# An encoder block in one kernel: the RMS norms split into a pass for the statistics and a pass that scales

## The chip, the cores and the metric

One Trainium2 chip. Each core runs the same program on its own element of the batch of 8, and the profile lists all eight cores. The metric is the device time of the slowest core, in microseconds, as the median of several executions.

## The reference

x is (8, 2048, 2048) in float32, one layer. What a core computes for its 2048 positions, cut to what matters:

```
h  = rms_norm(x, attn_norm)                # y = x * rsqrt(mean(x*x) + 1e-6) * g
proj = h @ w_in                            # 2048 x 10240
ya = windowed attention, yb = dilated attention, ga, gb = gates, all from proj
x  = x + (sigmoid(ga)*(ya @ w_branch_a) + sigmoid(gb)*(yb @ w_branch_b)) @ w_out
hf = rms_norm(x, ffn_norm)
x  = x + (gelu(dwconv3(hf @ w_ffn_gate)) * (hf @ w_ffn_up)) @ w_ffn_down
x  = x + sigmoid(rms_norm(x, ple_norm) @ w_ple_gate) * (p @ w_ple_proj)
return rms_norm(x, final_norm)
```

There are four RMS norms. Three feed a matmul, so their result is needed transposed, with the channels on the partitions.

## The kernel before

The order of work is written out by hand. Each operation is appended to the list of its engine (`T.add`), with the buffers it reads and writes; waits on semaphores are made from that. Each engine, and each DMA queue with it (SP's and POOL's), takes its list strictly in order. Weights are loaded by DMAs in POOL's queue, which also convert float32 to bf16; x, p and the stores are in SP's queue.

Stages: A1 makes hT, the normed and transposed x, in 16 tiles of 128 positions (line 368). A2 projects and attends, six units. B makes the gates, the branch projections and w_out, and stores the result in x1s in HBM. Then, for each half `th` of 1024 positions: load eight tiles of x1s into X1 and a ninth, the halo tile xh, which SP loads last; norm (lines 732 to 738) into hfT; barrier; MLP; barrier; norm for the embedding gate (line 837) into hfT; the gate's matmuls for eight blocks of w_pg and w_pp, whose loads are first in POOL's list of that stage (lines 844 and 846), two blocks ahead; the final norm (lines 865 to 880) and the store of the output; barrier.

`rmsnorm_tile` (line 325) does a whole tile: ACT squares it and sums along the row (the squares themselves go to the buffer xn and are overwritten), ACT takes Sqrt, VectorE the reciprocal `rs`, ACT multiplies the tile by `rs` into xn as bf16, PE makes 16 transposes into two PSUM banks, 6 and 7, and VectorE copies each bank out with a multiplication by the gain. `xts`, `xns`, `xn1s`, `xn3s` and `ost` have two buffers each (lines 351, 352, 723, 813, 822). In A1 the load of tile tt goes to `xts[tt % 2]` and so waits until tile tt-2 has been scaled.

The final norm needs no transposes. For each tile, with `ost[tt % 2]`:

```
ACT  Square of X1[tt] into ost[oi], sum into ss     (line 872)
ACT  Sqrt;  DVE  reciprocal rs                      (lines 874, 876)
DVE  ost[oi] = X1[tt] * rs * gB                     (line 877)
SP   store ost[oi]                                  (line 879)
```

Operations are recorded by helpers, so the profile shows the helper's line: L145 is any ACT activation (Square, Sqrt, Exp, Sigmoid), L177 ACT's multiplication by a per-row scalar, L157 a tensor-tensor operation, L165 scalar_tensor_tensor, L181 a reciprocal, L153 a transpose, L149 a matmul, L185 a DMA.

Of the kernel before, what the change touches and what calls it, by code (L numbers as in the profile page):

```python
# [10 lines left out]
BF16 = mybir.dt.bfloat16  # L11
AF = mybir.ActivationFunctionType
ALU = mybir.AluOpType

S = 2048
D = 2048
# [127 lines left out]
def I_act(out, in_, func, **kw):  # L144
    return lambda e: e.activation(out=out, in_=in_, func=func, **kw)  # L145
# [10 lines left out]
def I_tt(out, in0, in1, op):  # L156
    return lambda e: e.tensor_tensor(out=out, in0=in0, in1=in1, op=op)  # L157
# [6 lines left out]
def I_stt(out, in0, scalar, in1, op0, op1):  # L164
    return lambda e: e.scalar_tensor_tensor(out=out, in0=in0, scalar=scalar, in1=in1, op0=op0, op1=op1)  # L165


def I_copy(out, in_):
    return lambda e: e.tensor_copy(out=out, in_=in_)  # L169
# [6 lines left out]
def I_amul(out, in_, mul):  # L176
    return lambda e: e.mul(out=out, in_=in_, mul=mul)  # L177


def I_recip(out, in_):  # L180
    return lambda e: e.reciprocal(out=out, in_=in_)  # L181
# [39 lines left out]
def build_nc(stop_after=None):  # L221
# [29 lines left out]
    with ExitStack() as es:  # L251
# [42 lines left out]
        def prefetch_w(src2d, c0, ncols=128, nk=KC):  # L294
            preloaded[(id(src2d), c0)] = load_w_cols(src2d, c0, ncols, nk)
# [26 lines left out]
            else:  # L322
                T.add("dve", I_copy(out, in_), reads=reads, writes=writes)

        def rmsnorm_tile(xt, xres, gi, xn, xnres, slot, dst_fn, dstres, tbanks=(6, 7)):
            ss = stat[:, 0, slot:slot + 1]
            sq = stat[:, 1, slot:slot + 1]
            rs = stat[:, 2, slot:slot + 1]
            T.add("act", I_act(xn, xt, AF.Square, accum_out=ss), reads=[xres], writes=[xnres, ("ss", slot)])
            T.add("act", I_act(sq, ss, AF.Sqrt, scale=1.0 / D, bias=epsb[:, 0:1]), reads=[("ss", slot), "epsb"],  # L330
                  writes=[("sq", slot)])
            T.add("dve", I_recip(rs, sq), reads=[("sq", slot)], writes=[("rs", slot)])
            T.add("act", I_amul(xn, xt, rs), reads=[xres, ("rs", slot)], writes=[xnres])
            for half in range(2):
                b = tbanks[half]
                bv = banks[b][:].bitcast(BF16)
                for j in range(8):
                    kc = half * 8 + j
                    T.add("pe", I_tr(bv[:, j * 128:(j + 1) * 128], xn[:, kc * 128:(kc + 1) * 128], ident),
                          reads=[xnres, "ident"], writes=[("ps", b)])  # L340
                g_b = gfm[:, gi, half * 8:(half + 1) * 8].unsqueeze(2).to_broadcast([128, 8, 128])
                T.add("dve", I_tt(dst_fn(half), bv[:, 0:1024].rearrange("p (a b) -> p a b", a=8), g_b, ALU.mult),
                      reads=[("ps", b), "gfm"], writes=[dstres + (half,)])
# [6 lines left out]
        RA.off = 64 * 1024  # L350
        xts = [RA.alloc((D,), F32) for _ in range(2)]
        xns = [RA.alloc((D,), BF16) for _ in range(2)]
        assert RA.off <= 96 * 1024
        a2_units = [("A", 0), ("A", 1), ("B", 0), ("B", 1), ("B", 2), ("B", 3)]

# [9 lines left out]
        if stop_after != "A1":  # L365
            for c0 in unit_cols(*a2_units[0])[:4]:
                prefetch_w(w_in, c0)
        for tt in range(NT):
            bsel = tt % 2
            T.add("sp", I_dma(xts[bsel], x_d[tt * 128:(tt + 1) * 128, :]), writes=[("xt", bsel)], dma_key=("xt", bsel))  # L370
            rmsnorm_tile(xts[bsel], ("xt", bsel), 0, xns[bsel], ("xn", bsel), tt,
                         lambda half, tt=tt: hT[:, half * 8:(half + 1) * 8, tt * 128:(tt + 1) * 128], ("hT", tt))
        if stop_after == "A1":
            T.barrier()
            dbg["hT"] = nc.dram_tensor("dbg_hT", [128, KC * S], BF16, kind="ExternalOutput").ap()
# [341 lines left out]
        if stop_after not in ("A1", "A2", "B"):  # L717
# [3 lines left out]
            for th in range(2):  # L721
                RS.reset()
                xn1s = [RS.alloc((D,), BF16) for _ in range(2)]
                xh = RS.alloc((D,), F32)
                halT = RS.alloc((KC, 128), BF16)
                for tt in range(8):
# [2 lines left out]
                hrow = 1024 if th == 0 else 896  # L729
                hcol = 0 if th == 0 else 127  # L730
                T.add("sp", I_dma(xh, x1s[hrow:hrow + 128, :]), writes=["xh"], dma_key="xh")
                rmsnorm_tile(xh, "xh", 1, xn1s[0], ("xn1", 0), 8,
                             lambda half: halT[:, half * 8:(half + 1) * 8, :], ("halT",))
                T.add("dve", I_copy(hfT[:, :, 1024:1025], halT[:, :, hcol:hcol + 1]), reads=[("halT", 0), ("halT", 1)], writes=[("hfT", -1)])
                for tt in range(8):
                    rmsnorm_tile(X1[:, tt, :], ("X1", tt), 1, xn1s[(tt + 1) % 2], ("xn1", (tt + 1) % 2), tt,
                                 lambda half, tt=tt: hfT[:, half * 8:(half + 1) * 8, tt * 128:(tt + 1) * 128],
                                 ("hfT", tt))
                T.barrier()
                RS.reset()  # L740
                aT = RS.alloc((11, 1024), BF16)
# [69 lines left out]
                T.barrier()  # L811
                RS.reset()
                xn3s = [RS.alloc((D,), BF16) for _ in range(2)]
                pT = RS.alloc((2, 1024), BF16)
                pf = [RS.alloc((256,), F32) for _ in range(2)]
                pb = [RS.alloc((256,), BF16) for _ in range(2)]
# [17 lines left out]
                    T.add("act", I_acopy(pT[:, :, tt * 128:(tt + 1) * 128], bv[:, 0:256].rearrange("p (a b) -> p a b", a=2)),  # L834
                          reads=[("ps", b)], writes=[("pT", tt)])
                for tt in range(8):
                    rmsnorm_tile(X1[:, tt, :], ("X1", tt), 2, xn3s[tt % 2], ("xn3", tt % 2), tt,
                                 lambda half, tt=tt: hfT[:, half * 8:(half + 1) * 8, tt * 128:(tt + 1) * 128],
                                 ("hfT", tt))
                PB_ = [0, 1, 2, 3, 4]  # L840
                c3 = [0]
                for fb in range(8):
# [5 lines left out]
                    for tt in range(8):  # L848
# [14 lines left out]
                        xsl = X1[:, tt, fb * 256:(fb + 1) * 256]  # L863
                        T.add("dve", I_tt(xsl, xsl, tm3[i3], ALU.add), reads=[("tm3", i3), ("X1", tt)], writes=[("X1", tt)])
                for tt in range(8):
                    trow = th * 1024 + tt * 128
                    oi = tt % 2
                    slot = 8 + tt % 2
                    ss = stat[:, 0, slot:slot + 1]
                    sq = stat[:, 1, slot:slot + 1]  # L870
                    rs = stat[:, 2, slot:slot + 1]
                    T.add("act", I_act(ost[oi], X1[:, tt, :], AF.Square, accum_out=ss), reads=[("X1", tt)],
                          writes=[("ost", oi), ("ss", slot)])
                    T.add("act", I_act(sq, ss, AF.Sqrt, scale=1.0 / D, bias=epsb[:, 0:1]), reads=[("ss", slot), "epsb"],
                          writes=[("sq", slot)])
                    T.add("dve", I_recip(rs, sq), reads=[("sq", slot)], writes=[("rs", slot)])
                    T.add("dve", I_stt(ost[oi], X1[:, tt, :], rs, gB, ALU.mult, ALU.mult),
                          reads=[("X1", tt), ("rs", slot), "gB"], writes=[("ost", oi)])
                    T.add("sp", I_dma(out_d[trow:trow + 128, :], ost[oi]), reads=[("ost", oi)], writes=[("out", trow)],
                          dma_key=("ost", oi))  # L880
                T.barrier()
# [121 lines left out]
```

How the kernel before makes its waits and increments, by code:

```python
    def emit(self, eng, engobj, csem, dsem):  # L113
        waited = {}
        n_wait = 0
        for op in self.ops[eng]:
            need = {}
            for d in op["deps"]:
                dop = self.ops[d[0]][d[1]]
                if dop["key"] is not None:
                    k = ("d", dop["key"])
                    v = dop["dval"]
                else:
                    k = ("c", d[0])
                    v = dop["val"]
                if need.get(k, 0) < v:
                    need[k] = v
            for k, v in need.items():
                if waited.get(k, 0) < v:
                    sem = dsem[k[1]] if k[0] == "d" else csem[k[1]]
                    engobj.wait_ge(sem, v)
                    waited[k] = v
                    n_wait += 1
            if op["fn"] is None:
                continue
            ins = op["fn"](engobj)
            if op["key"] is not None:
                ins.then_inc(dsem[op["key"]], 16)
            elif op["inc"]:
                ins.then_inc(csem[eng], 1)
        return n_wait
```

## Time and profile before

| | |
|---|---|
| median of 3 runs | 4692.4 us (4690.31 to 4728.83) |
| the profiled execution, its own time | 4746.15 us |
| its span on the slowest core (core 4) | 4744.6 us |
| spans of the eight cores | 4682.7 to 4744.6 us |
| PE busy | 3993.4 us, 84% |
| VectorE (DVE) busy | 1241.0 us, 26% |
| ScalarE (ACT) busy | 904.5 us, 19% |
| GpSimd (POOL) busy | 772.5 us, 16% |

The busy shares are means over the whole span. The stages differ: there are long stretches in which PE is nearly always busy, and short ones, around the norms, in which it is not. The norms' stretches are A1 at the start, about 91 us ahead of each MLP with its loads, about 73 us ahead of each gate with the loads of p, and about 43 us at the end of each half.

### The profile page before, as it was taken

What the parts mean: (1) busy time and instruction counts of PE and PEld (TensorE: products, weight loads), DVE (VectorE), ACT (ScalarE), POOL (GpSimd) and SP (SyncE); (2) the same over time, 40 slices, a digit from 0 to 9 for tenths busy, and PEclk for the clock granted to TensorE, in tenths of its full rate; (3) what the DMA queues carried; (4) which work ended last, traced back from release to release, by engine and by line L of the source; (5) the groups of instructions that cost most, each with busy time, mean ns of one, the idle gap of its engine ahead of it and who ended that gap; (6) DMA issues with size and microseconds to landing.
All of it is one profiled execution on the core that took longest, in us unless ns stands there. A gap on an engine that the chain in (4) does not pass through costs nothing.

```text
span 4744.6 us, 58310 instructions; the slowest of 8 cores (4682.7 to 4744.6 us)
## 1 busy us (share of the span) xinstructions
PE 3993.4 (84%) x22164; PEld 2005.7 (42%) x22164; DVE 1241.0 (26%) x1790; ACT 904.5 (19%) x1494; POOL 772.5 (16%) x712
## 2 busy tenths in 40 slices
PE   2887887978679989995799999995919999999956
PEld 2332444444334434442344444443814444444455
DVE  3111222122211112111333333322432332323234
ACT  6234222132101001101311111103241010101042
POOL 0225134041311101110111111110001111101000
PEclk9998999999889999997799999996959999999978
DMA  6221322411466887687567676762438666667434
GB/s 167 27 30 21 32 30 26 36 23 13 47 58 62 123 151 70 67 133 188 58 77 73 74 75 75 77 80 39 61 151 80 85 65 82 67 80 72 69 48 111
DMA packets 774001, 344.19 MB, mean 73 GB/s; under 512 B 649440, under 2 KB 749920, under 8 KB 767072
## 3 DMA queue, kind: packets, MB, share of 16 engines
q0 software_dynamic: 744064, 245.39, 48.2%
q1 hardware_dynamic: 29664, 95.06, 6.4%
q8 instruction: 183, 3.00, 0.3%
q14 instruction: 90, 0.74, 0.1%
HBM read 552.23 MB, written 33.55 MB: 123 GB/s over the span
## 4 chain that ended last, share of the span: by engine, by line
PE 75%; DMA 11%; ACT 5%; issue 4%; POOL 3%; DVE 2%; SPq 0%; ACTq 0%; POOLq 0%; DVEq 0%
PE ps L149 74%; DMA Wt<-w_in 6%; ACT St L145 3%; POOL St L157 3%; DMA St<-w_out 1%; DVE Pt L157 1%; DMA St<-x1s 1%; DMA Pt<-x 1%; DMA St<-p 1%; ACT St L173 1%; DMA out<-St 1%; DVE St L165 0%; PE ps L153 0%; ACT St L177 0%; ACT Pt L145 0%
## 5 line engine op out<-in xcount | busy, mean ns | idle before, releaser
L149 PE MATMUL ps<-Pt,Wt 128*128 128x512 bf16 (+1 forms) x12928 | 2564.7, 358 | 128.4 <-DMA Wt<-w_in 110.1
L149 PEld LDWEIGHTS ps<-Pt,Wt 128*128 128x128 bf16 x12928 | 1165.3, 98 | 1518.7 <-issue 194.5
L149 PE MATMUL ps<-St 128*128 128x512 bf16 (+2 forms) x4856 | 985.5, 346 | 181.9 <-POOL St L157 138.7
L149 PEld LDWEIGHTS ps<-St 128*128 128x128 bf16 x4856 | 468.4, 100 | 671.0 <-issue 273.1
L157 DVE TENSOR_TENSOR St<-St,ps 128x512 bf16<-128x512 f32 (+2 forms) x432 | 262.7, 609 | 937.9 <-PE ps L149 684.3
L145 ACT ACTIVATE St<-ps 128x512 f32<-128x512 f32 (+2 forms) x540 | 261.4, 505 | 1102.8 <-PE ps L149 1100.5
L173 ACT COPY St<-ps 128x512 f32<-128x512 f32 (+3 forms) x294 | 128.8, 470 | 1244.6 <-PE ps L149 1183.8
L185 POOL DMA_DIRECT2D Wt<-w_in x112 | 128.7, 1150 | 1327.7 <-PE ps L149 1197.3
L153 PE MATMUL ps<-Ct,St 128*128 128x128 bf16 x800 | 85.7, 283 | 301.0 <-ACT St L177 247.8
L157 POOL TENSOR_TENSOR St<-St 128x512 bf16<-128x512 f32 (+3 forms) x284 | 291.1, 1052 | 161.2 <-ACT St L145 133.8
L185 POOL DMA_DIRECT2D Wt<-w_g x88 | 127.1, 1444 | 957.0 <-PE ps L149 650.3
L157 DVE TENSOR_TENSOR Pt<-ps,Pt 128x512 f32<-128x512 f32 x256 | 159.0, 683 | 458.2 <-PE ps L149 458.2
L169 DVE CAST St<-ps 128x512 bf16<-128x512 f32 (+1 forms) x128 | 103.7, 855 | 616.1 <-PE ps L149 616.1
L149 PE MATMUL ps<-St,Pt 128*128 128x256 bf16 x2048 | 246.8, 274 | 0.0
L161 DVE TENSOR_SCALAR St<-St,Ct 128x1024 f32<-128x1024 f32 x88 | 71.6, 813 | 631.1 <-ACT St L173 631.1
L145 ACT ACTIVATE St<-St 128x1024 f32<-128x1024 f32 (+2 forms) x128 | 125.8, 983 | 551.2 <-DVE St L165 334.4
L165 DVE SCALAR_TENSOR_TENSOR St<-St,Ct 128x1024 f32<-128x1024 f32 x176 | 226.0, 1284 | 18.4
L149 PEld LDWEIGHTS ps<-St,Pt 128*128 128x128 bf16 x2048 | 201.6, 98 | 24.2
L153 PEld LDWEIGHTS ps<-Ct,St 128*128 128x128 bf16 x800 | 71.1, 128 | 319.3 <-issue 316.9
L173 ACT CAST St<-ps 128x512 bf16<-128x512 f32 (+1 forms) x128 | 93.5, 790 | 538.5 <-PE ps L149 538.4
L185 POOL DMA_DIRECT2D Wt<-w_u x88 | 100.9, 1147 | 395.3 <-PE ps L149 395.3
L157 DVE TENSOR_TENSOR Pt<-ps,Ct 128x1024 bf16<-128x1024 bf16 x96 | 113.1, 1220 | 165.2 <-PE ps L153 165.2
(41 smaller groups left out, 1197.8 us busy)
## 6 DMA issues: line engine op xcount, KB each, us to landing
Wt<-w_in POOLq DMA_DIRECT2D x112, 512.0 KB, 6.8
Wt<-w_g POOLq DMA_DIRECT2D x88, 512.0 KB, 6.9
Wt<-w_u POOLq DMA_DIRECT2D x88, 512.0 KB, 6.6
St<-w_d POOLq DMA_DIRECT2D x32, 1408.0 KB, 14.7
Pt<-x SPq DMA_DIRECT2D x16, 1024.0 KB, 4.8
St<-x SPq DMA_DIRECT2D x64, 256.0 KB, 8.7
x1s<-St SPq DMA_DIRECT2D x64, 256.0 KB, 7.4
Pt<-x1s SPq DMA_DIRECT2D x16, 1024.0 KB, 15.0
```

The costliest lines, as they stand in the source:

```text
L145: return lambda e: e.activation(out=out, in_=in_, func=func, **kw)
L149: return lambda e: e.matmul(out, lhsT=lhsT, rhs=rhs, start=start, stop=stop, skip_group_check=True)
L153: return lambda e: e.transpose(out=out, in_=in_, identity=ident)
L157: return lambda e: e.tensor_tensor(out=out, in0=in0, in1=in1, op=op)
L161: return lambda e: e.tensor_scalar(out=out, in0=in0, scalar1=s1, scalar2=s2, op0=op0, op1=op1)
L165: return lambda e: e.scalar_tensor_tensor(out=out, in0=in0, scalar=scalar, in1=in1, op0=op0, op1=op1)
L169: return lambda e: e.tensor_copy(out=out, in_=in_)
L173: return lambda e: e.copy(out=out, in_=in_)
L185: return lambda e: e.dma_start(out=out, in_=in_)
```

## The change

`rmsnorm_tile` is split in three. `rms_stats` squares a tile into a new scratch buffer (`junk`, two per stage) and sums. `rms_rstd(s0, s1)` takes Sqrt and reciprocal for the slots s0 to s1 in one instruction each. `rms_apply` scales, transposes and copies out; the scaling is on ACT or on POOL by its argument `eng`.

- A1: each tile's `rms_stats` is recorded before the Sqrt, reciprocal, scaling and transposes of the tile before. All scaling is on POOL.
- Ahead of the MLP: nine `rms_stats` (the halo tile first), one `rms_rstd` for all, nine `rms_apply`: halo on ACT, tiles 0, 2, 4, 6 on POOL, 1, 3, 5, 7 on ACT.
- Ahead of the gate: eight, one, eight; even tiles on POOL, odd ones on ACT. The loads of w_pg and w_pp are recorded after them, as before.
- Final norm: eight `rms_stats`, one `rms_rstd`; even tiles as before in one DVE instruction, odd ones with ACT's multiplication by rs into `ost`, then POOL's multiplication by gB in place.

```diff
+        def rms_stats(xt, xres, slot, junk):
+            jb = junk[slot % 2]
+            T.add("act", I_act(jb, xt, AF.Square, accum_out=stat[:, 0, slot:slot + 1]), reads=[xres],
+                  writes=[("ss", slot), ("junk", id(junk), slot % 2)])
+
+        def rms_rstd(s0, s1):
+            T.add("act", I_act(stat[:, 1, s0:s1], stat[:, 0, s0:s1], AF.Sqrt, scale=1.0 / D, bias=epsb[:, 0:1]),
+                  reads=[("ss", k_) for k_ in range(s0, s1)] + ["epsb"], writes=[("sq", k_) for k_ in range(s0, s1)])
+            T.add("dve", I_recip(stat[:, 2, s0:s1], stat[:, 1, s0:s1]),
+                  reads=[("sq", k_) for k_ in range(s0, s1)], writes=[("rs", k_) for k_ in range(s0, s1)])
+
+        def rms_apply(xt, xres, gi, xn, xnres, slot, dst_fn, dstres, eng="act", tbanks=(6, 7)):
             rs = stat[:, 2, slot:slot + 1]
...
+            if eng == "act":
+                T.add("act", I_amul(xn, xt, rs), reads=[xres, ("rs", slot)], writes=[xnres])
+            else:
+                T.add("pool", (lambda e, o=xn, i_=xt, s1=rs: e.tensor_scalar_mul(out=o, in0=i_, scalar1=s1)),
+                      reads=[xres, ("rs", slot)], writes=[xnres])
             for half in range(2):
...
+        def a1_apply(tt):
+            bsel = tt % 2
+            rms_rstd(tt, tt + 1)
+            rms_apply(xts[bsel], ("xt", bsel), 0, xns[bsel], ("xn", bsel), tt,
+                      lambda half, tt=tt: hT[:, half * 8:(half + 1) * 8, tt * 128:(tt + 1) * 128], ("hT", tt), eng="pool")
+
         for tt in range(NT):
             bsel = tt % 2
             T.add("sp", I_dma(xts[bsel], x_d[tt * 128:(tt + 1) * 128, :]), writes=[("xt", bsel)], dma_key=("xt", bsel))
-            rmsnorm_tile(xts[bsel], ("xt", bsel), 0, xns[bsel], ("xn", bsel), tt,
-                         lambda half, tt=tt: hT[:, half * 8:(half + 1) * 8, tt * 128:(tt + 1) * 128], ("hT", tt))
+            rms_stats(xts[bsel], ("xt", bsel), tt, junkA)
+            if tt >= 1:
+                a1_apply(tt - 1)
+        a1_apply(NT - 1)
...
                 for tt in range(8):
-                    rmsnorm_tile(X1[:, tt, :], ("X1", tt), 2, xn3s[tt % 2], ("xn3", tt % 2), tt,
-                                 lambda half, tt=tt: hfT[:, half * 8:(half + 1) * 8, tt * 128:(tt + 1) * 128],
-                                 ("hfT", tt))
+                    rms_stats(X1[:, tt, :], ("X1", tt), tt, junk3)
+                rms_rstd(0, 8)
+                for tt in range(8):
+                    rms_apply(X1[:, tt, :], ("X1", tt), 2, xn3s[tt % 2], ("xn3", tt % 2), tt,
+                              lambda half, tt=tt: hfT[:, half * 8:(half + 1) * 8, tt * 128:(tt + 1) * 128],
+                              ("hfT", tt), eng=("pool" if tt % 2 == 0 else "act"))
...
                 for tt in range(8):
+                    rms_stats(X1[:, tt, :], ("X1", tt), tt, junk3)
+                rms_rstd(0, 8)
+                for tt in range(8):
                     trow = th * 1024 + tt * 128
                     oi = tt % 2
...
+                    if tt % 2 == 0:
+                        T.add("dve", I_stt(ost[oi], X1[:, tt, :], stat[:, 2, tt:tt + 1], gB, ALU.mult, ALU.mult),
+                              reads=[("X1", tt), ("rs", tt), "gB"], writes=[("ost", oi)])
+                    else:
+                        T.add("act", I_amul(ost[oi], X1[:, tt, :], stat[:, 2, tt:tt + 1]),
+                              reads=[("X1", tt), ("rs", tt)], writes=[("ost", oi)])
+                        T.add("pool", I_tt(ost[oi], ost[oi], gB, ALU.mult), reads=[("ost", oi), "gB"], writes=[("ost", oi)])
                     T.add("sp", I_dma(out_d[trow:trow + 128, :], ost[oi]), reads=[("ost", oi)], writes=[("out", trow)],
                           dma_key=("ost", oi))
```

## Rows read from the trace of the kernel before

**Rows 1.** The page: busy time of POOL, and the chain that ended last.
```profile
PE 3993.4 (84%) x22164; PEld 2005.7 (42%) x22164; DVE 1241.0 (26%) x1790; ACT 904.5 (19%) x1494; POOL 772.5 (16%) x712
...
PE 75%; DMA 11%; ACT 5%; issue 4%; POOL 3%; DVE 2%; SPq 0%; ACTq 0%; POOLq 0%; DVEq 0%
```

**Rows 2.** Busy time by stretch (A1; final norm of the first half): columns in the first row.
```profile
core 4: us, PE busy (x) PEld busy (x) DVE busy (x) ACT busy (x) POOL busy (x), PEclk, DMA share, GB/s
0.00:117.14 117.14, 29.63 (x257) 26.11 (x258) 37.65 (x51) 72.15 (x69) 4.91 (x8) 1.00 0.64 170
...
3433.20:3476.00 42.80, 0.38 (x4) 0.10 (x1) 20.75 (x19) 19.79 (x26) 0.00 (x0) 0.53 0.48 196
```

**Rows 3.** Timeline of A1: start us, duration us, engine, line, operation, idle before.
```profile
77.84 2.00 ACT L177 ACTIVATE Pt<-Pt,Ct 128x2048 bf16<-128x2048 f32 x1 [1.61 <-DVE Ct L181]
...
80.09 1.87 PE L153 MATMUL ps<-Ct,Pt 128*128 128x128 bf16 x16 [4.03 <-ACT Pt L177]
81.21 2.36 DVE L157 TENSOR_TENSOR Pt<-ps,Ct 128x1024 bf16<-128x1024 bf16 x2 [3.46 <-PE ps L153]
...
83.48 0.15 DVE L181 RECIPROCAL Ct<-Ct 128x1 f32<-128x1 f32 x1
83.73 2.00 ACT L177 ACTIVATE Pt<-Pt,Ct 128x2048 bf16<-128x2048 f32 x1 [1.28 <-DVE Ct L181]
```

**Rows 4.** Groups by shape, whole span: count, busy us, mean ns of one, idle before.
```profile
L157 POOL TENSOR_TENSOR St<-St 128x512 bf16<-128x512 f32 x164 | 204.5, 1265 | 127.9 <-ACT St L145 100.8 <-PE ps L149 26.5 <-POOL St L157 0.2
...
L157 POOL TENSOR_TENSOR St<-St 128x128 bf16<-128x128 f32 x48 | 21.8, 455 | 0.0
...
L161 DVE TENSOR_SCALAR St<-St,Ct 128x1024 f32<-128x1024 f32 x88 | 71.6, 813 | 631.1 <-ACT St L173 631.1
```

**Rows 5.** The chain in A1, in order of time: start us, duration us, what.
```profile
19.62 14.08 DMA Pt<-x
...
54.25 2.01 ACT Pt L177
56.38 4.77 DMA Pt<-x
```

**Rows 6.** Timeline of the norm ahead of the MLP, first half.
```profile
2235.23 1.91 ACT L145 ACTIVATE St<-St 128x2048 bf16<-128x2048 f32 x1 [153.30 <-DMA St<-x1s]
...
2237.31 1.28 ACT L145 ACT_TABLE_LOAD   x1
2238.60 0.29 ACT L145 ACTIVATE Ct<-Ct 128x1 f32<-128x1 f32 x1
2239.00 0.17 DVE L181 RECIPROCAL Ct<-Ct 128x1 f32<-128x1 f32 x1 [35.06 <-ACT Ct L145]
2239.26 2.00 ACT L177 ACTIVATE St<-St,Ct 128x2048 bf16<-128x2048 f32 x1 [0.36 <-DVE Ct L181]
...
2289.86 2.36 DVE L157 TENSOR_TENSOR Pt<-ps,Ct 128x1024 bf16<-128x1024 bf16 x2 [3.46 <-PE ps L153]
```

**Rows 7.** Norm ahead of the gate, first half: timeline, then the loads of w_pg.
```profile
3256.86 1.91 ACT L145 ACTIVATE St<-Pt 128x2048 bf16<-128x2048 f32 x1
...
3305.68 3.62 PE L149 MATMUL ps<-St,Pt 128*128 128x256 bf16 x16
...
L185 POOL DMA_DIRECT2D St<-w_pg x16: 1140/1173/1188, 3233.6 to 4670.8; - x16
...
DMA to landing us min/median/max: 9.6/9.9/17.6
```

**Rows 8.** Timeline of the final norm, first half: its first Square.
```profile
3434.07 1.90 ACT L145 ACTIVATE St<-Pt 128x2048 f32<-128x2048 f32 x1
```

**Rows 9.** The chain in the same stretch: start us, duration us, what.
```profile
3438.17 2.36 DVE St L165
...
3440.60 4.12 DMA out<-St
...
3444.86 2.01 ACT St L145 x2
...
3471.23 4.77 DMA out<-St
```

More of the change, by code:

```diff
@@ L323, in evac_copy @@
                 T.add("dve", I_copy(out, in_), reads=reads, writes=writes)
-        def rmsnorm_tile(xt, xres, gi, xn, xnres, slot, dst_fn, dstres, tbanks=(6, 7)):
-            ss = stat[:, 0, slot:slot + 1]
-            sq = stat[:, 1, slot:slot + 1]
-            rs = stat[:, 2, slot:slot + 1]
[L329 to L333, printed above, removed]
+        def rms_stats(xt, xres, slot, junk):
[8 more added lines that the diff above has]
+        def rms_apply(xt, xres, gi, xn, xnres, slot, dst_fn, dstres, eng="act", tbanks=(6, 7)):
+            rs = stat[:, 2, slot:slot + 1]
+            if eng == "act":
[3 more added lines that the diff above has]
+                      reads=[xres, ("rs", slot)], writes=[xnres])
             for half in range(2):
@@ L352, in build_nc @@
         xns = [RA.alloc((D,), BF16) for _ in range(2)]
+        junkA = [RA.alloc((D,), BF16) for _ in range(2)]
         assert RA.off <= 96 * 1024
@@ L723, in build_nc @@
                 xn1s = [RS.alloc((D,), BF16) for _ in range(2)]
+                junk1 = [RS.alloc((D,), BF16) for _ in range(2)]
                 xh = RS.alloc((D,), F32)
@@ L731, in build_nc @@
                 T.add("sp", I_dma(xh, x1s[hrow:hrow + 128, :]), writes=["xh"], dma_key="xh")
-                rmsnorm_tile(xh, "xh", 1, xn1s[0], ("xn1", 0), 8,
-                             lambda half: halT[:, half * 8:(half + 1) * 8, :], ("halT",))
-                T.add("dve", I_copy(hfT[:, :, 1024:1025], halT[:, :, hcol:hcol + 1]), reads=[("halT", 0), ("halT", 1)], writes=[("hfT", -1)])
+                rms_stats(xh, "xh", 8, junk1)
                 for tt in range(8):
-                    rmsnorm_tile(X1[:, tt, :], ("X1", tt), 1, xn1s[(tt + 1) % 2], ("xn1", (tt + 1) % 2), tt,
-                                 lambda half, tt=tt: hfT[:, half * 8:(half + 1) * 8, tt * 128:(tt + 1) * 128],
-                                 ("hfT", tt))
+                    rms_stats(X1[:, tt, :], ("X1", tt), tt, junk1)
+                rms_rstd(0, 9)
+                rms_apply(xh, "xh", 1, xn1s[0], ("xn1", 0), 8,
+                          lambda half: halT[:, half * 8:(half + 1) * 8, :], ("halT",), eng="act")
+                T.add("dve", I_copy(hfT[:, :, 1024:1025], halT[:, :, hcol:hcol + 1]), reads=[("halT", 0), ("halT", 1)],
+                      writes=[("hfT", -1)])
+                for tt in range(8):
+                    rms_apply(X1[:, tt, :], ("X1", tt), 1, xn1s[(tt + 1) % 2], ("xn1", (tt + 1) % 2), tt,
+                              lambda half, tt=tt: hfT[:, half * 8:(half + 1) * 8, tt * 128:(tt + 1) * 128],
+                              ("hfT", tt), eng=("pool" if tt % 2 == 0 else "act"))
                 T.barrier()
@@ L813, in build_nc @@
                 xn3s = [RS.alloc((D,), BF16) for _ in range(2)]
+                junk3 = [RS.alloc((D,), BF16) for _ in range(2)]
                 pT = RS.alloc((2, 1024), BF16)
@@ L836, in build_nc @@
                 for tt in range(8):
-                    rmsnorm_tile(X1[:, tt, :], ("X1", tt), 2, xn3s[tt % 2], ("xn3", tt % 2), tt,
-                                 lambda half, tt=tt: hfT[:, half * 8:(half + 1) * 8, tt * 128:(tt + 1) * 128],
-                                 ("hfT", tt))
+                    rms_stats(X1[:, tt, :], ("X1", tt), tt, junk3)
+                rms_rstd(0, 8)
+                for tt in range(8):
+                    rms_apply(X1[:, tt, :], ("X1", tt), 2, xn3s[tt % 2], ("xn3", tt % 2), tt,
+                              lambda half, tt=tt: hfT[:, half * 8:(half + 1) * 8, tt * 128:(tt + 1) * 128],
+                              ("hfT", tt), eng=("pool" if tt % 2 == 0 else "act"))
                 PB_ = [0, 1, 2, 3, 4]
@@ L865, in build_nc @@
                 for tt in range(8):
+                    rms_stats(X1[:, tt, :], ("X1", tt), tt, junk3)
+                rms_rstd(0, 8)
+                for tt in range(8):
                     trow = th * 1024 + tt * 128
                     oi = tt % 2
[L868 to L878, printed above, removed]
+                    if tt % 2 == 0:
[5 more added lines that the diff above has]
+                        T.add("pool", I_tt(ost[oi], ost[oi], gB, ALU.mult), reads=[("ost", oi), "gB"], writes=[("ost", oi)])
                     T.add("sp", I_dma(out_d[trow:trow + 128, :], ost[oi]), reads=[("ost", oi)], writes=[("out", trow)],
```

## The prediction

> **What bounds the kernel now.** I read the chain of waits first: PE holds 75% of it, and ACT, DVE and the DMAs share the rest; POOL is busy for 16% of the span [rows 1]. The change touches no projection matmul, so it can act only where PE is not the bound. The busy time by stretch shows where that is [rows 2]: in stage A1, which makes hT (0 to 117 us), PE works 30 us of 117, ACT 72 us and POOL 5 us; in the final norm of a half (43 us) PE does nothing and POOL nothing. The norm ahead of the MLP and the one ahead of the embedding gate are of the same sort. Each of the last three comes twice, once per half. Together these seven stretches are some 530 us of 4745. I price each by its own timeline.
>
> The rhythm of one tile stands in [rows 3]. Scaling pass to scaling pass is 5.89 us (77.84 to 83.73). In it: ACT scales for 2.0, 0.25 later PE transposes, 1.12 later VectorE starts its two evictions (2.36 together), and the next tile's reciprocal, queued on VectorE behind them, starts 2.27 after the first began; 0.25 later ACT scales again. The Square of the next tile runs beside this. So the present ring is ACT, PE, VectorE and round again, with the reciprocal behind the evictions as its link.
>
> **Pool's scaling pass, P.** No row has a tensor-by-scalar on Pool. From below the nearest is VectorE's, 0.81 us for 1024 elements, so 1.6 for 2048. From above it is Pool's own product of two tensors: 455 ns at 128 and 1265 ns at 512 elements, so 2.11 ns an element over 185 ns, 4.5 us at 2048 [rows 4]. I take half of the slope, since one tensor is read and not two: P = 2.35, against ACT's 2.00. The ends 1.6 and 4.5 stay for the range.
> The Trainium skill, page GPSIMD Engine Reference, section 4.1, says that a one-input operation on this engine goes at roughly line rate. By that P would be about 1.9 (an estimate from its 1.2 GHz), and the sum below some 9 us smaller; no run here shows it.
>
> **Stage A1.** Here I expect the larger loss. Two buffers hold x. The load of tile t+2 waits for the scaling of t, as before. But the Square of t+2 now stands ahead of the Sqrt of t+1 in ACT's queue, and ACT takes its instructions in order. So the scaling of t+1 now waits for the load of t+2, and that for the scaling of t. Nothing of the load is hidden any more. The new ring: end of scaling to issue 0.13, load 4.77 [rows 5], landing to Square 0.14 (as after a store, below), Square to the next ACT instruction 2.08, Sqrt to reciprocal 0.40, reciprocal to scaling 0.26 [rows 6], together 7.8, plus P: 10.2 us a tile instead of 5.9. The reciprocal is no longer late by VectorE: its evictions end about 3.8 after the scaling, inside the 7.8.
> Start: the load issued at 19.6 took 14.1 us behind the first weight loads [rows 5]. The new one is issued at about 22.7, lands at about 34.5, and tile 1 is scaled from 37.4. Thirteen rings later, at 169.6, tile 14 starts; tile 15 waits only for VectorE, so it starts at 169.6 + 2.35 + 0.25 + 1.12 + 2.27 + 0.25 = 175.8. The first projection matmul follows after P, 0.25 and PE's 1.87: 180.3 instead of 117.1. **+63 us.** The bias table's load is queued on SP behind these loads and still lands before PE is ready; Pool's next w_in loads wait for a slot that PE frees later, so they cost nothing.
>
> **Norm ahead of the MLP, twice.** Before: from the first Square, 2235.2, to the last eviction, 2289.86 + 2.36 = 2292.2 [rows 6], 57.0 us. The halo tile is loaded last and its Square is first, so all nine loads have landed. After: nine Squares at 2.08 (18.7), one table load 1.3, Sqrt and reciprocal 0.7. Then ACT and Pool scale in turns, each with one of the two xn buffers, and each buffer is free again after its transposes. Per two tiles, P + 0.25 + about 2.3 for transposes against the bank evictions is 4.9, hardly more than VectorE's 2 x 2.36. Halo 2.0 + 0.25, then four such pairs 19.6, then the last 1.12 + 2.36: 46.0. The gain is 11 us, twice: **-22 us.** Against P = 4.5 the pair takes 6.9 and the gain is 5 to 6.
>
> **Norm ahead of the gate, twice.** Before: Square at 3256.9 to first gate matmul at 3305.7 [rows 7], 48.8 us. After: 16.6 of Squares and 2.2 for table, Sqrt and reciprocal, so Pool scales tile 0 from 3275.7, and tiles 2, 4, 6 at 4.9 each: its last pass ends at 3292.8. PE is through at about 3297. But the loads of w_pg stand behind Pool's four passes. They were issued at 3233.6, long before need; now the first is issued at 3292.8 and takes 9.6 [rows 7]: first gate matmul at about 3302.4. So 9 us are won in the norm and 5 to 6 of them given back in a new wait on w_pg: **-3.3 us, twice, -7.** With P = 4.5 it is +5 each.
>
> **Final norm, twice.** Before: 3434.07, to the last store's landing at 3471.23 + 4.77 = 3476.0 [rows 8, 9], 41.9 us, in pairs of tiles. After: eight Squares 16.6, then 2.1 until the first product starts, 3452.7; formerly the first store was out by then. Even tiles need VectorE's 2.35. Odd ones need ACT's multiply (2.0), 0.1, Pool's product (4.5 by [rows 4]), 0.1, store 4.1, 0.14: 10.9 until ost[1] is free. SP takes stores in order, so an even tile's store waits for the odd one ahead. Four rings, 43.6: 3496.3. **+20.3 us, twice, +41.** Batching the Sqrt saves no table load, there was one before too.
>
> **Sum:** 63 - 22 - 7 + 41 = **+75 us**. It is made against the profiled execution, 4746 us with its span of 4744.6 on the slowest core, so 4821. That execution is 54 above the median of the runs, 4692.4; the seven stretches do not carry this excess (they repeat within 1 us between halves), so I add 75 to the median: **4767 us**.
>
> **Rivals.** (a) Pool's pass costs as its two-tensor product, 4.5: A1 +34 more, the MLP norms +11, the gate norms +17: 4829. For: it is Pool's only priced work here. Against: one operand fewer. 15%.
> (b) VectorE and Pool block each other in the final norm: Pool's product and VectorE's two-tensor product start within a microsecond of each other in each ring. If VectorE goes first and holds Pool out, each of three rings gains 2.35: +14, 4781. No row has the two overlapping. 10%.
> The Trainium skill, page SBUF — State Buffer, states such an exclusive lock of the shared port pair for a VectorE operation with two SBUF inputs against a Pool operation that reads SBUF; no trace here shows it yet.
> (c) Not slower: the two rings are bound by engines and not by transfers. If x landed before the previous scaling ended, A1 would keep its old link, 5.9 + 0.35, +6; and if the stores of the odd tiles were free in time, the final norm would go at Pool's 4.5 a pair, 18.7 + 2.1 + 18 + 4.1, +1 each. Sum 6 - 22 - 7 + 2 = -21: 4671. It decides where the transfer takes less than P; the rows show 4.8 and 4.1 to 4.8 against 2.35. 8%.
> (d) Only A1 stays hidden, the final norm as forecast: 6 - 22 - 7 + 41 = +18: 4710. 6%.
>
> **How the numbers follow.** My forecast has 58%, the rest (3%) is a gain I can't name. Range: P = 1.6 takes 12 off A1, fewer microseconds in the ring for shorter loads some 14 more, so 4738; rival (a) is the upper end, 4830. About 1%, 47 us, is what a measurement can tell from no change. Slower by more: forecast, (a), (b) = 83%. Within: (c), (d) = 14%. Faster: 3%.
>
> **What would show it.** In A1: scaling pass to scaling pass 10.2, ACT idle before Square, released by the load of x, and first projection matmul at 180. In the MLP norm: nine Squares in a row and 46 us. At the gate: PE released by w_pg, not by its transposes. In the final norm: rings of 11 us with Pool's product the longest, and 62 us. A pitch under 7 in A1 would fell the forecast; so would a Pool pass far from 2.35 for its size.

## The result, and the profile after

The ratio of the changed kernel to the kernel before is **1.0267, 95% interval 1.0197 to 1.0337**: slower by 2.7%, some 125 us. Forecast were +75 us (ratio 1.016), 4767 us, in a range of 4738 to 4830. The median of ten executions is 5187.54 us (4827.81 to 5541.34) against 4737.34 (4690.31 to 5451.84) for ten of the kernel before. Most of the changed kernel's executions, and some of the other's, ran with one die or both at a lower granted clock (down to 0.79, where it is 0.93 to 0.94 otherwise); the ratios in this document leave these out, and the medians of executions do not. The profiled execution took 4827.81 us, the slowest core in it 4826.2.

The page of the changed kernel, busy time by engine, then the chain that ended last:

```profile
PE 3959.1 (82%) x21824; PEld 1999.9 (41%) x22164; DVE 1236.8 (26%) x1738; ACT 841.5 (17%) x1426; POOL 982.1 (20%) x752
...
PE 73%; DMA 10%; POOL 7%; issue 5%; ACT 4%; DVE 1%; SPq 0%; POOLq 0%; ACTq 0%; DVEq 0%
```

Against [rows 1], POOL has 210 us more to do and is 7% of the chain instead of 3. All stages can be cut out of the two traces at fixed points: the first projection matmul, SP's first load of x in stage B, of x1s and of gB, and the first MLP and gate matmul. The medians of the eight cores, in us:

| stretch | before | after | difference | forecast |
|---|---|---|---|---|
| A1 | 117.4 | 227.2 | +110 | +63 |
| A2 | 1099.6 | 1098.3 | -1 | 0 |
| B | 944.6 | 921.8 | -23 | 0 |
| loads and norm ahead of the MLP, two | 91.9, 91.3 | 89.7, 89.4 | -4 | -22 |
| loads and norm ahead of the gate, two | 72.9, 72.6 | 71.6, 71.6 | -2 | -7 |
| gate matmuls and final norm, two | 169.5, 169.9 | 189.8, 190.2 | +41 | +41 |
| MLP, two | 933.5, 933.8 | 933.3, 933.6 | 0 | 0 |

The norms together cost +144 us, and B, in which nothing was changed, gives 23 back in this pair of executions.

Busy time of the changed kernel in four stretches of core 0 (columns as in [rows 2]): A1, the two norms of the first half, its final norm.

```profile
0.00:229.50 229.50, 29.86 (x257) 26.26 (x259) 39.30 (x51) 40.66 (x53) 91.96 (x24) 1.00 0.33 87
2254.90:2345.70 90.80, 17.33 (x144) 14.47 (x146) 21.62 (x21) 28.84 (x25) 26.37 (x8) 0.50 0.37 113
3279.80:3351.70 71.90, 18.17 (x145) 13.56 (x146) 19.18 (x17) 30.40 (x38) 25.50 (x8) 0.55 0.23 48
3479.30:3540.80 61.50, 0.00 (x0) 0.00 (x0) 18.33 (x7) 25.09 (x23) 18.11 (x4) 0.54 0.33 136
```

In A1, ACT has 41 us of work instead of 72 [rows 2], POOL 92 instead of 5, PE the same 30: no engine is busy for half of the 229 us. ACT, the busiest engine before, has less work, and the stage takes twice the time.

**A1.** One ring of the timeline (start us, duration us, engine, line, operation, idle before):

```profile
171.62 5.44 POOL L341 TENSOR_SCALAR Pt<-Pt,Ct 128x2048 bf16<-128x2048 f32 x1 [7.78 <-DVE Ct L181]
...
177.31 1.86 PE L153 MATMUL ps<-Ct,Pt 128*128 128x128 bf16 x16 [11.36 <-POOL Pt L341]
178.43 2.35 DVE L157 TENSOR_TENSOR Pt<-ps,Ct 128x1024 bf16<-128x1024 bf16 x2 [7.03 <-PE ps L153]
181.97 1.91 ACT L145 ACTIVATE Pt<-Pt 128x2048 bf16<-128x2048 f32 x1 [10.84 <-DMA Pt<-x]
...
183.88 0.28 ACT L145 ACTIVATE Ct<-Ct 128x1 f32<-128x1 f32 x1
184.26 0.16 DVE L181 RECIPROCAL Ct<-Ct 128x1 f32<-128x1 f32 x1 [3.48 <-ACT Ct L145]
184.65 5.44 POOL L341 TENSOR_SCALAR Pt<-Pt,Ct 128x2048 bf16<-128x2048 f32 x1 [7.59 <-DVE Ct L181]
```

Pool's pass ends at 177.06, ACT sits idle until x lands and squares at 181.97, then Sqrt, reciprocal, next pass at 184.65. In [rows 3] the reciprocal came out behind VectorE's evictions; here VectorE has been free since 180.8 and waits for ACT. The ring is the forecast one, 7.6 between passes against a forecast 7.8. What is not as forecast is the pass, 5.44 us and not 2.35.

**The norm ahead of the MLP.** A pair of tiles, core 0:

```profile
2318.20 5.44 POOL L341 TENSOR_SCALAR St<-Pt,Ct 128x2048 bf16<-128x2048 f32 x1 [2.29 <-PE ps L153]
...
2320.89 2.00 ACT L177 ACTIVATE St<-Pt,Ct 128x2048 bf16<-128x2048 f32 x1 [5.66 <-PE ps L153]
...
2323.89 1.87 PE L153 MATMUL ps<-Ct,St 128*128 128x128 bf16 x16 [3.09 <-POOL St L341]
...
2325.98 5.44 POOL L341 TENSOR_SCALAR St<-Pt,Ct 128x2048 bf16<-128x2048 f32 x1 [2.35 <-PE ps L153]
```

From one Pool pass to the next it is 7.8 us for two tiles, against 2 x 5.9 before and 4.9 forecast. PE waits 3.09 for Pool, while ACT, done long before, waits for its buffer.

**Ahead of the gate.** First Square, Pool's load of w_pg behind its last pass, first gate matmul:

```profile
3295.90 1.91 ACT L145 ACTIVATE St<-Pt 128x2048 bf16<-128x2048 f32 x1
...
3336.37 5.44 POOL L341 TENSOR_SCALAR St<-Pt,Ct 128x2048 bf16<-128x2048 f32 x1 [2.24 <-PE ps L153]
...
3341.76 1.20 POOL L185 DMA_DIRECT2D St<-w_pg  x1
...
3351.65 3.42 PE L149 MATMUL ps<-St,Pt 128*128 128x256 bf16 x16 [4.96 <-DMA St<-w_pg]
```

The new wait on w_pg is there, 4.96 us. From the first Square to the first gate matmul it is 55.8 us, against 48.8 in [rows 7]: 7 slower. The stretch as a whole is yet 1 us shorter, since the first Square now comes 16 us after the load of gB, with which the stage starts, and not 24.

**Final norm.** First half, core 0:

```profile
3499.02 4.63 POOL L157 TENSOR_TENSOR St<-St 128x2048 f32<-128x2048 f32 x1 [48.81 <-ACT St L177]
...
3503.33 2.46 DVE L165 SCALAR_TENSOR_TENSOR St<-Pt,Ct,St 128x2048 f32<-128x2048 f32 x1 [4.04 <-DMA out<-St]
3507.82 2.00 ACT L177 ACTIVATE St<-Pt,Ct 128x2048 f32<-128x2048 f32 x1 [8.95 <-DMA out<-St]
3509.96 4.49 POOL L157 TENSOR_TENSOR St<-St 128x2048 f32<-128x2048 f32 x1 [6.32 <-ACT St L177]
3510.36 6.24 DVE L165 SCALAR_TENSOR_TENSOR St<-Pt,Ct,St 128x2048 f32<-128x2048 f32 x1 [4.57 <-DMA out<-St]
3518.57 2.00 ACT L177 ACTIVATE St<-Pt,Ct 128x2048 f32<-128x2048 f32 x1 [8.75 <-DMA out<-St]
3520.71 4.49 POOL L157 TENSOR_TENSOR St<-St 128x2048 f32<-128x2048 f32 x1 [6.26 <-ACT St L177]
3521.13 6.22 DVE L165 SCALAR_TENSOR_TENSOR St<-Pt,Ct,St 128x2048 f32<-128x2048 f32 x1 [4.53 <-DMA out<-St]
```

From one multiply of ACT to its next it is 10.75 us, with Pool's 4.49 the longest part: 10.9 had been forecast. New is VectorE's instruction: it took 2.36 in [rows 9] and takes 6.24 here. It starts 0.4 us after Pool's product and ends 2.15 after that ends. All three shown do so, also the one that starts only 0.3 before Pool's end and takes 2.46: VectorE gets on only once Pool is through. The Trainium skill, page SBUF — State Buffer, section "SBUF: two separate sides", describes exactly this: a VectorE operation with two SBUF inputs and a Pool operation that reads SBUF exclude each other, and the first to start holds the ports. The trace agrees. It costs nothing here: the chain of waits through this stretch runs from ACT to Pool to the store and back to ACT, and VectorE's instruction is not in it.

### The profile page after: what moved, and what is told of

It reads as the page before. It is cut to its first block, busy times and chain, and to the rows that moved or that the text cites. A ratio compares the mean times of both kernels' runs of the same rounds, so it can differ in the third digit from the quotient of the medians.

```text
span 4826.2 us, 57905 instructions; the slowest of 8 cores (4806.0 to 4826.2 us)
## 1 busy us (share of the span) xinstructions
PE 3959.1 (82%) x21824; PEld 1999.9 (41%) x22164; DVE 1236.8 (26%) x1738; ACT 841.5 (17%) x1426; POOL 982.1 (20%) x752
## 4 chain that ended last, share of the span: by engine, by line
PE 73%; DMA 10%; POOL 7%; issue 5%; ACT 4%; DVE 1%; SPq 0%; POOLq 0%; ACTq 0%; DVEq 0%
PE ps L149 72%; DMA Wt<-w_in 5%; POOL St L157 3%; ACT St L145 2%; DMA Pt<-x 2%; POOL Pt L341 2%; POOL St L341 2%; DMA St<-x1s 1%; PE ps L153 1%; ACT St L173 1%; DMA out<-St 1%; DMA Wt<-w_out 1%; DMA St<-w_out 1%; ACT St L177 0%; DMA St<-w_pg 0%
## 5 line engine op out<-in xcount | busy, mean ns | idle before, releaser
L149 PE MATMUL ps<-Pt,Wt 128*128 128x512 bf16 (+1 forms) x12670 | 2535.6, 357 | 109.2 <-DMA Wt<-w_in 74.6
L149 PE MATMUL ps<-St 128*128 128x512 bf16 (+2 forms) x4786 | 975.3, 344 | 174.9 <-POOL St L157 139.1
L157 POOL TENSOR_TENSOR St<-St 128x512 bf16<-128x512 f32 (+4 forms) x292 | 327.4, 1148 | 294.5 <-ACT St L177 135.2
L153 PE MATMUL ps<-Ct,Pt 128*128 128x128 bf16 x256 | 29.8, 308 | 199.4 <-POOL Pt L341 199.4
```

The costliest lines, as they stand in the source:

```text
L149: return lambda e: e.matmul(out, lhsT=lhsT, rhs=rhs, start=start, stop=stop, skip_group_check=True)
L153: return lambda e: e.transpose(out=out, in_=in_, identity=ident)
```

## The experiments

The theory was that A1's loss is two things of like size: the order in ACT's queue puts the load of x into the ring, and Pool's pass is dear. The rivals were one of the two alone. Times of A1 are medians over the cores, to the first projection matmul.

**1. The order turned back, Pool still scales.**
```diff
-            rms_stats(xts[bsel], ("xt", bsel), tt, junkA)
             if tt >= 1:
                 a1_apply(tt - 1)
+            rms_stats(xts[bsel], ("xt", bsel), tt, junkA)
```


> The changed kernel, but in stage A1 the Sqrt, reciprocal and scaling of tile t-1 are recorded before the Square of tile t; scaling stays on Pool (5.44 us a pass in the changed kernel's trace). Theory (the load of x is in the ring because the Square of t+2 stands ahead of the Sqrt of t+1 in ACT's queue): the load is hidden again, the ring is the old one with Pool in ACT's place, 5.89 - 2.0 + 5.44 = 9.3 us a tile, and the first projection matmul comes at about 35 + 15 x 9.3 = 175 us. Rival (the ring is set by Pool and SP's queue whatever ACT's order): 13.0 to 13.4 us a tile and 225 to 230 us, as in the changed kernel.

Measured: A1 168.3 us (175 expected, 225 to 230 by the rival). Pool's passes in the timeline:
```profile
66.39 5.44 POOL L341 TENSOR_SCALAR Pt<-Pt,Ct 128x2048 bf16<-128x2048 f32 x1 [4.02 <-DVE Ct L181]
75.87 5.44 POOL L341 TENSOR_SCALAR Pt<-Pt,Ct 128x2048 bf16<-128x2048 f32 x1 [4.04 <-DVE Ct L181]
85.17 5.44 POOL L341 TENSOR_SCALAR Pt<-Pt,Ct 128x2048 bf16<-128x2048 f32 x1 [3.86 <-DVE Ct L181]
```
That is 9.4 us a tile. Two lines swapped are worth 59 us, with the same work on the same engines.

**2. The order of the change, ACT scales.**
```diff
-                      ... ("hT", tt), eng="pool")
+                      ... ("hT", tt), eng="act")
```


> The changed kernel, with the scaling in stage A1 on ACT (2.0 us) and the order of recording unchanged. Theory (ring = transfer of x and statistics, 7.8, plus the scaling pass): 9.8 us a tile, first projection matmul at 38 + 13 x 9.8 + 12 = 177 us. Rival (the time of A1 went only to Pool's long pass, the transfer is hidden): 5.9 us a tile and 117 us, as before the change.

Measured: A1 173.4 us (177 expected, 117 by the rival). ACT waits for x before each Square:
```profile
81.78 1.91 ACT L145 ACTIVATE Pt<-Pt 128x2048 bf16<-128x2048 f32 x1 [5.12 <-DMA Pt<-x]
```
So neither part alone makes the loss. With the unchanged kernel and the changed one the four cases are complete: old order with ACT 117, old order with Pool 168, new order with ACT 173, both 227. The order costs 56 to 59 us, Pool 51 to 54, and they add up, since both lie in one ring.

**3. Three buffers for x.**
```diff
-        xts = [RA.alloc((D,), F32) for _ in range(2)]
+        xts = [RA.alloc((D,), F32) for _ in range(3)]
```


> The changed kernel, with three buffers for x in stage A1 instead of two; Pool scales, order of recording unchanged. Theory (the wait is on a free buffer for the load): the load of t+3 waits for the scaling of t and is over by the time it is needed; what is left is evictions, reciprocal, Pool's pass, transposes: 9.3 us a tile, first projection matmul at about 175 us, the same as with the order turned. Rival (Pool's pass itself is stretched or Pool's queue is behind): 13 us a tile stay.

The indices into `xts` go by three as well, and `xns` keeps two buffers. Measured: A1 171.5 us (175 expected). The third buffer does what the turned order does. It is the wait for a free buffer, behind which the Square stands, that the change had made.

**4. A1 undone, the rest as changed.**

> The changed kernel with stage A1 as it was before the change. A1 117 us, the other norms as in the changed kernel (89.7 us of the stretch ahead of the MLP, 71.6 ahead of the gate, 189.8 from the first gate matmul to the next half's loads). Open question: stage B, which is between 930 and 989 us on the cores before and 914 to 929 after, with nothing of it changed. Theory S (cores that enter B less closely together hinder each other less; before they enter within 4 us of each other, after within 8): B is 930 to 989 us again here, median about 945. Rival (B differs from one execution to the next and the change has no part in it): B can be anything from 914 to 989, also with A1 as before; a median under 930 would speak for it.

Measured: A1 115.7; the other norms unchanged (89.4, 71.2, 189.2); the median over the cores is 4715 us in place of 4818. Stage B: 915 to 1006 us, median 929.5, on a program that up to the end of B is the one before. That speaks for the rival, but only just, since its mark was a median under 930; experiment 10 asks again.

**5. Four forms of Pool's pass.**
```diff
+  form 0: e.tensor_scalar_mul(out=o, in0=i_, scalar1=rs)
+  form 1: e.tensor_tensor(out=o, in0=i_, in1=rs.to_broadcast([128, D]), op=ALU.mult)
+  form 2: e.tensor_scalar_mul(out=o, in0=i_, scalar1=1.0)
+  form 3: e.tensor_copy(out=o, in_=i_)
```


> The changed kernel, in which Pool's scaling pass of stage A1 has four forms in turn, by tile: 0, 4, 8, 12 as in the changed kernel (tensor by the per-row scalar from SBUF), 1, 5, 9, 13 tensor times tensor with the scalar read as a second tensor of step 0, 2, 6, 10, 14 tensor by the constant 1.0, 3, 7, 11, 15 a plain copy (the last two leave the scaling out). All 128x2048, float32 in, bf16 out. What makes the pass 5.44 us, where 2.35 was forecast and 4.53 is what its two-tensor product of this size took in the final norm? Theory (the per-row scalar from SBUF is what is dear): 5.4, about 4.5, about 2, about 2. Rival 1 (float32 to bf16 is dear on Pool in every form): 5.4 in all four. Rival 2 (every one-tensor operation on Pool costs as much as one with a product, whatever its second operand): 5.4, 4.5, 5.4, 2.

Groups by shape (forms 0, 2, 1, 3: count, busy us, mean ns, idle before), core 3:
```profile
L343 POOL TENSOR_SCALAR Pt<-Pt,Ct 128x2048 bf16<-128x2048 f32 x4 | 21.7, 5435 | 39.4 <-DVE Ct L181 39.4
L347 POOL TENSOR_SCALAR Pt<-Pt 128x2048 bf16<-128x2048 f32 x4 | 21.4, 5362 | 31.0 <-DVE Ct L181 31.0
L345 POOL TENSOR_TENSOR Pt<-Pt,Ct 128x2048 bf16<-128x2048 f32 x4 | 14.4, 3598 | 35.0 <-DVE Ct L181 35.0
L349 POOL CAST Pt<-Pt 128x2048 bf16<-128x2048 f32 x4 | 7.6, 1888 | 27.5 <-DVE Ct L181 27.5
```
My theory (the scalar from SBUF) and rival 1 (the conversion) fall. Rival 2 is near: the constant scalar is as dear as the one from SBUF, so it is Pool's tensor_scalar as such, 2.65 ns an element at this size, while the copy with the same conversion takes 1.89 us. But the product of two tensors, with the scalar read at step 0, takes 3.60 and not 4.5: the same result for two thirds of the time. Where it comes from inside Pool, no run tells. The Trainium skill's line on one-input operations at about line rate (GPSIMD Engine Reference, section 4.1) fits the copy, 1.89 us, and not tensor_scalar, 5.4; the measurement decides.

**6. Final norm all on VectorE, batch kept.**
```diff
-                    if tt % 2 == 0:
+                    if True:
```


> The changed kernel, with all eight scalings of the final norm in VectorE's single instruction; the eight Squares, then one Sqrt, stay. Theory (of the 20 us that the final norm lost, the batch costs some 2 and the way over ACT and Pool the rest): Squares 15.3, table load, Sqrt and reciprocal 2.1, then two buffers in a ring of 2.35 + 0.1 + 4.1 + 0.14 = 6.7 us for two tiles, 4 x 6.7 = 27: 44 us, so 172 us from the first gate matmul to the next half's loads (189.8 in the changed kernel, 169.5 before). Rival (the loss is the batch, since no store can start for 17 us): 185 us or more.

Measured: 176.0 and 176.3 us (172 expected, 185 by the rival), against 189.8 with the change and 169.7 before. Of the 20 us a half, the way over ACT and Pool is 14, the batch 6. The batch was under-priced, at 2. VectorE's instructions on core 0, one line for each of the four rounds of two tiles (in the last round, its first instruction alone):
```profile
3487.30 4.61 DVE L165 SCALAR_TENSOR_TENSOR St<-Pt,Ct,St 128x2048 f32<-128x2048 f32 x2 [0.17 <-DVE Ct L181]
...
3493.74 4.79 DVE L165 SCALAR_TENSOR_TENSOR St<-Pt,Ct,St 128x2048 f32<-128x2048 f32 x2 [1.83 <-DMA out<-St]
3500.24 4.72 DVE L165 SCALAR_TENSOR_TENSOR St<-Pt,Ct,St 128x2048 f32<-128x2048 f32 x2 [1.71 <-DMA out<-St]
3506.80 2.35 DVE L165 SCALAR_TENSOR_TENSOR St<-Pt,Ct,St 128x2048 f32<-128x2048 f32 x1 [1.84 <-DMA out<-St]
```
The rounds follow each other in 6.5 us, as expected; but the last one ends only with its second store, at 3516.0, 9.2 us after it began. From the first Square to the end it is 47.1 us (median over the cores), against 41.9 and 42.7 before and 44 expected. The other microsecond lies in the gate matmuls ahead of the first Square.

**7. w_pg first.** The first two loads of w_pg and w_pp recorded right behind the load of gB.

> The changed kernel, with the first two loads of w_pg and w_pp ahead of Pool's scaling passes, at the start of the stage, as they ran before the change. In the changed kernel the stretch up to the first gate matmul is 71.7 us, in it 16 us until the first Square and 5 us in which PE waits for w_pg. Theory (loads of w_pg at the start hold back the loads of p: 24 us until the first Square before, 16 in the changed kernel): the wait of 5 us goes and 8 come at the start, so 74 to 75 us. Rival (the wait for w_pg is a pure loss): 66.7 us.

Measured: 73.6 and 73.7 us against 71.6 (74 to 75 expected, 66.7 by the rival). On core 0, the load of gB, the first Square, and the first gate matmul, which no longer waits for w_pg:
```profile
3267.47 0.33 SPq L185 DMA_DIRECT2D St<-gfin  x1
...
3290.05 1.91 ACT L145 ACTIVATE St<-Pt 128x2048 bf16<-128x2048 f32 x1
...
3340.42 3.62 PE L149 MATMUL ps<-St,Pt 128*128 128x256 bf16 x16
```
The first Square comes 23 us after the load of gB instead of 16. The theory holds within a microsecond: the loads are late in the changed kernel and still not a loss, because issued early they hold up the loads of p by more (7 us) than PE waits later (5 us).

**8. A version from the traces: ACT alone scales.** The edit, abridged and partly in words:
```diff
+        for tt in range(4):
+            a1_load(tt)                 # four buffers for x
+        a1_stats(0)
+        a1_stats(1)                     # Square, Sqrt, reciprocal
+        for tt in range(NT):
+            # ACT scales tile tt; then a1_load(tt + 4), a1_stats(tt + 2); then transposes, evictions
...
-  ahead of MLP and gate: eng="pool" / "act" in turns
+  ahead of MLP and gate: eng="act"
+  T.add("pool", <first two loads of w_pg, w_pp>, reads=[("pT", 7)])
+  final norm, by tile: rms_stats(X1[tt]) into junk3; rms_rstd(tt, tt + 1); I_stt into ost[oi]; store
```


> A version made of what the traces show. No scaling on Pool. A1: four buffers for x, Square, Sqrt and reciprocal two tiles ahead and recorded ahead of the evictions, ACT scales: bound by ACT (1.9 + 0.2 + 0.3 + 2.0 = 4.4 us a tile) from about 34 us, when the weight loads are through, so about 98 us instead of 117. Norm ahead of the MLP: batched Squares, ACT scales all nine, 2.45 a tile by VectorE: stretch of 89.7 us goes to 79. Ahead of the gate: batched, ACT scales, w_pg loaded when p is transposed: 16 + 38.5 = 55 us instead of 73 before. Final norm: Squares into scratch and never behind a store, Sqrt by tile: 4.1 + 4 x 6.7 + 4 = 35 us instead of 42. Sum 19 + 2 x (12 + 18 + 7) = 93 us less than before, ratio 0.980. Rival (a saved microsecond in a norm comes back in stage B, which took 914 to 989 us on the cores before): no clear gain, ratio 0.99 to 1.00.

Measured: **ratio 0.9776, interval 0.965 to 0.990**, against the kernel before (0.980 expected). It rests on two executions of seven; the medians of all executions are alike, 4758.39 of seven against 4756.33 of eleven. The lowest execution is 4598.23 us, that of the kernel before on the same chip 4698.08. Medians over the cores: A1 93.5 (98 expected), ahead of the MLP 81.3 and 80.5 (79), ahead of the gate 56.9 and 56.0 (55), gate and final norm 161.2 and 160.7 (162.5), together 95 us off. It beats both kernels.

The rival was that B takes the saved time back. On cores 2, 3, 6 and 7 it does not: B takes 923 to 931 us there, and these cores' spans are 4569 to 4592 us, against 4669 to 4689 on the six cores of experiment 10 that are not held up in B. On cores 0, 1, 4 and 5 B took 1009 to 1029 us in the profiled execution; experiment 10 shows such long stages B in the kernel before too. A1's tiles follow each other in 4.2 us, ACT without a gap (core 2):
```profile
52.27 1.99 ACT L177 ACTIVATE Pt<-Pt,Ct 128x2048 bf16<-128x2048 f32 x1
52.46 0.16 DVE L181 RECIPROCAL Ct<-Ct 128x1 f32<-128x1 f32 x1 [1.71 <-ACT Ct L145]
...
54.16 1.89 ACT L145 ACTIVATE Pt<-Pt 128x2048 bf16<-128x2048 f32 x1
...
56.24 0.29 ACT L145 ACTIVATE Ct<-Ct 128x1 f32<-128x1 f32 x1
56.44 1.99 ACT L177 ACTIVATE Pt<-Pt,Ct 128x2048 bf16<-128x2048 f32 x1
```

**9. The split as in the change, Pool's pass in its cheaper form.**
```diff
-                T.add("pool", (lambda e, ...: e.tensor_scalar_mul(out=o, in0=i_, scalar1=s1)),
+                T.add("pool", I_tt(xn, xt, rs.to_broadcast([128, D]), ALU.mult),
```


> The changed kernel, with every scaling pass of Pool done as a product of two tensors, the per-row scalar read as the second with step 0 (3.60 us in the run with four forms, against 5.44). The split over the engines stays. Theory (the ring of A1 is 7.8 plus Pool's pass, and in the norms of the halves a pair of tiles is Pool's pass plus 2.3): first projection matmul 227 - 15 to 16 x 1.84 = 198 us; stretch ahead of the MLP 89.7 - 4 x 1.5 = 84; ahead of the gate Pool's last pass and with it the load of w_pg come some 7 us earlier, 65. Rival (Pool's pass takes longer beside VectorE's and ACT's work in the norms of the halves): the same in A1, but no more than 1 to 2 us in the others.

Pool's passes in A1:
```profile
141.34 3.60 POOL L157 TENSOR_TENSOR Pt<-Pt,Ct 128x2048 bf16<-128x2048 f32 x1 [8.02 <-DVE Ct L181]
152.59 3.60 POOL L157 TENSOR_TENSOR Pt<-Pt,Ct 128x2048 bf16<-128x2048 f32 x1 [7.65 <-DVE Ct L181]
```
Measured: A1 200.4 (198 expected), ahead of the MLP 83.2 and 82.8 (84), ahead of the gate 64.9 and 64.2 (65). The rival falls; the price of the pass alone moves these stretches, as the ring says. At 3.6 us the change does win time in two of the half's norms against before: 8.6 us a half ahead of the MLP and 8.2 ahead of the gate. The median over the cores is 4768, still 84 above the 4684 of the kernel before on the same chip (experiment 10): A1 and the final norm lose more.

**10. The kernel before, once more.**

> The kernel before the change, one more profiled execution. Only stage B is asked about. In the first profile of this kernel it took 930 to 989 us, median 945; with the change it took 914 to 929, median 922. Theory R (B differs between executions by pairs of cores, and the change has no part in it): another execution of the same program gives another picture, with most cores at 915 to 945 and none, one or two pairs far above. Rival (the kernel before always has 930 to 989, and the change's later start or wider spacing of the cores relieves B): again a median near 945 and no core under 925.

Measured: B takes 918, 918, 924, 924, 928, 943, 992 and 1004 us, median 926; the two long ones are cores 0 and 1. In the first profile of this kernel they were cores 4 and 5 (989 and 976). PE's largest wait in B, core 0 and then core 2 of this run, each as line, for what, us in total, times, longest:
```profile
PE ps L149 <- DMA Wt<-w_in: 122.1, 46, 20.0
```
```profile
PE ps L149 <- DMA Wt<-w_in: 63.2, 48, 12.1
```
The same weight loads, waited for twice as long on one pair of cores. Theory R holds: B's length differs from one execution to the next, by pairs. The two medians of the kernel before, 944.6 and 926, lie 19 us apart, so the 23 us between the profiles of before and after need no effect of the change. What a pair shares, and why it is hit, is open.

## Why the prediction was wrong

The sign and the places were right; the size was not. Point by point:

- **Pool's pass, P.** This is the step that failed. It was taken as half of the slope of Pool's two-tensor product, 2.35 us, in bounds of 1.6 and 4.5. It is **5.44**, above the upper bound. The 4.5 was right for what it is, Pool's product of two tensors (4.49 in the final norm), but it was wrong as a bound: a product of two tensors was held to be the most that one tensor can cost. Experiment 5 priced the pass in four forms, 2 took it out, and 9 moved it alone.
- **A1.** Ring and start were right: with 5.44 in place of 2.35 the sum of the prediction gives 180.3 + 16 x 3.09 = 229.7; core 0 shows 229.5, the median is 227.2. Experiments 1 to 3 show each link of it. Forecast +63, measured +110.
- **Norm ahead of the MLP.** Batch and alternation were there, the pair of tiles took 7.8 for 4.9: -22 became -4. With the real P the sum as written would have given +1 a half. A small counter-error: Squares back to back come at 1.89 us, not 2.08.
- **Ahead of the gate.** The new wait on w_pg was forecast at 5 to 6 us and is 4.96. With the real P the step as written gives +8 to +9 a half, where -1.2 was measured. Missing was the other side of the moved loads: as long as w_pg is not loading, the first Square, which waits for p, comes 7 to 8 us sooner (experiment 7).
- **Final norm.** +41 forecast, +41 measured, ring 10.75 for 10.9. That was the part whose longest operation had rows to price it from. About 1 us a half of the 20 lies ahead of the first Square, where the sum had nothing. Experiment 6 gives 6 us a half to the batch and 14 to the way over ACT and Pool.
- **Rivals.** (a), Pool's pass at the two-tensor price, was nearest, and still too small. Its term for the MLP norms, +11, is also less than its own ring gives, four pairs of tiles at 2.15 more in each half, +17; so it should have read 4835. (b) came in its harmless half: VectorE stands, not Pool. (c) and (d) fell: the loads and the stores are in the rings.
- **The measured time.** The sum of the norms, +144 us or 3.1% of 4696, lies inside the interval of the ratio (1.020 to 1.034). By the ratio the time is 4818 (4785 to 4850), inside the range of 4738 to 4830, but that is luck: Pool's pass lay above the bound that the upper end was made from, and the norms alone give 4692 + 144 = 4836. The lower end is 3 us lower than its own two terms give. The median of all ten executions, 5187.54, lies far outside the range, and no step of the sum and no experiment bears on why.

## What to carry to other kernels

Before work goes to another engine, price that very operation there with one short run; a neighbouring operation is no bound, neither from above nor from below. Where an operation waits for a buffer, look at what stands behind it in the same engine's queue: a statistics pass recorded one place too early put a transfer into every ring, 56 to 59 us for two lines of order. Spreading work helps only if the engine that ends the ring gets less of it; here ACT had been 62% busy in A1, and what was needed was to keep it fed (93.5 us), not to relieve it (227 us).

## What the runs showed of the hardware

- Pool's tensor_scalar on 128x2048, float32 to bf16, takes 5.44 us with the scalar from SBUF and 5.36 with a constant; the same product as tensor_tensor with the scalar read at step 0 takes 3.60, a full two-tensor product in float32 4.5, a converting copy 1.89.
- A VectorE instruction with two SBUF inputs that began 0.4 us behind a Pool product ended 2.15 us after that was over: it is logged with 6.24 us in place of 2.35, and not with idle time ahead of it.
- Squares with a row sum follow each other in 1.89 us, though each is logged as 1.90 and its accumulator read, which starts 1.80 after it, as 0.19 more: the read overlaps the next.
- Stage B, in which PE waits 60 us and more for weight loads, takes 914 to 958 us on most cores, and 976 to 1045 on one or two pairs of cores in seven of the twelve profiled executions, whatever the kernel. As the slowest core is the measure, this alone moves a result by more than 1%: 4756 us on core 0 in experiment 10 against 4669 to 4689 on the six cores without it.
